# Second and third norm by row half, folded pool bias, and dense unread TensorE products during its waits

## What was changed

The roots and the scaling of the second and third norm are done for one row half at a time, with a root taken ahead of each pair. The pooling bias is multiplied by scale and gate and added to the residual while PE makes the pooling product, and the product is signalled by half. While PE waits it multiplies the identity with four copies of itself (512 columns, f32) into a bank that nobody reads, a fixed number of times after each of several signals. POOL and ACT wait for both halves of the third norm.

```diff
@@ scalar
-            squares(hlat, u_tok, small[:, 12:14], "sq2", "h2")
-            act.wait_ge(S("ms2"), 1)
-            nc.scalar.activation(small[:, 12:14], small[:, 12:14], ACT.Sqrt).then_inc(S("rt2"), 1)
-            act.wait_ge(S("u2_ready"), 1)
+            def half_roots(first_col, n):
+
+                nc.scalar.activation(small[:, 50:51], small[:, 8:9], ACT.Sqrt)
+                squares(hlat, u_tok, small[:, first_col:first_col + 2], f"sq{n}", f"h{n}")
+                for t in range(TT):
+                    col = small[:, first_col + t:first_col + t + 1]
+                    act.wait_ge(S(f"ms{n}"), t + 1)
+                    nc.scalar.activation(col, col, ACT.Sqrt).then_inc(S(f"rt{n}"), 1)
+
+            half_roots(12, 2)
+            act.wait_ge(S("u2_ready"), 2)
...
-            squares(hlat, u_tok, small[:, 16:18], "sq3", "h3")
-            act.wait_ge(S("ms3"), 1)
-            nc.scalar.activation(small[:, 16:18], small[:, 16:18], ACT.Sqrt).then_inc(S("rt3"), 1)
+            half_roots(16, 3)
@@ tensor
-            pe.wait_ge(S("u2_ready"), 1)
+            def keep_busy(spare, name, count, n):
+
+                pe.wait_ge(S(name), count)
+                for _ in range(n):
+                    mm(psum(spare, 4, P), ident, ident.unsqueeze(1).to_broadcast([P, 4, P]), start=True, stop=True)
+
+            keep_busy(6, "piece_used", FFN_UNITS, 3)
+            keep_busy(6, "h2", 1, 3)
+            keep_busy(6, "h2", 2, 2)
+            keep_busy(6, "ms2", 2, 1)
+            keep_busy(6, "u2_ready", 1, 2)
+            pe.wait_ge(S("u2_ready"), 2)
...
-            ins.then_inc(S("pool_pe"), 1)
-            pe.wait_ge(S("u3_ready"), 1)
+                ins.then_inc(S("pool_pe"), 1)
+            keep_busy(3, "h3", 1, 2)
+            keep_busy(3, "h3", 2, 2)
+            keep_busy(3, "ms3", 2, 1)
+            keep_busy(3, "u3_ready", 1, 2)
+            pe.wait_ge(S("u3_ready"), 2)
...
             ins.then_inc(S("logits"), 1)
+            keep_busy(3, "logits", 1, 3)
             pe.wait_ge(S("mask"), 1)
@@ vector
-            norm(small[:, 12:14], 2, bd[:, 0], bd[:, 1], "u2_ready", 1)
+            def half_norm(t, first_col, n, shift, scale, done):
+
+                col = small[:, first_col + t:first_col + t + 1]
+                dve.wait_ge(S(f"sq{n}"), t + 1)
+                ts(col, col, 1.0 / D, EPS, MUL, ADD).then_inc(S(f"ms{n}"), 1)
+                dve.wait_ge(S(f"rt{n}"), t + 1)
+                link(V.reciprocal(col, col))
+                link(stt(u_tok[:, t], hlat[:, t], col, scale, MUL, MUL))
+                link(tt(u_tok[:, t], u_tok[:, t], shift, ADD))
+                dve.sem_inc(S(done), 1)
...
+            half_norm(0, 12, 2, bd[:, 0], bd[:, 1], "u2_ready")
+            half_norm(1, 12, 2, bd[:, 0], bd[:, 1], "u2_ready")
+            link(tt(bd[:, 4], bd[:, 4], Ysb, MUL))
+            for t in range(TT):
+                ins = tt(hlat[:, t], hlat[:, t], bd[:, 4], ADD)
+            link(ins)
             dve.wait_ge(S("rows_c"), 64)
             link(stt(bd[:, 1], bd[:, 1], 1.0, bd[:, 3], ADD, MUL))
-            dve.wait_ge(S("pool_pe"), 1)
-            for j in range(4):
-                link(tt(uq[:, j], bank[4 + j][:, :], half(bd[:, 4], j), ADD))
-                link(tt(uq[:, j], uq[:, j], half(Ysb, j), MUL))
-                link(tt(hq[:, j], hq[:, j], uq[:, j], ADD))
-                if j % 2:
-                    dve.sem_inc(S("h3"), 1)
-            norm(small[:, 16:18], 3, bd[:, 0], bd[:, 1], "u3_ready", 1)
+            for t in range(TT):
+                dve.wait_ge(S("pool_pe"), t + 1)
+                for j in (2 * t, 2 * t + 1):
+                    link(tt(uq[:, j], bank[4 + j][:, :], half(Ysb, j), MUL))
+                    link(tt(hq[:, j], hq[:, j], uq[:, j], ADD))
+                dve.sem_inc(S("h3"), 1)
+            half_norm(0, 16, 3, bd[:, 0], bd[:, 1], "u3_ready")
+            half_norm(1, 16, 3, bd[:, 0], bd[:, 1], "u3_ready")
```

More of the change, by code:

```diff
@@ L444, in _ @@
             pool.wait_ge(S("places"), 1)
-            pool.wait_ge(S("u3_ready"), 1)
+            pool.wait_ge(S("u3_ready"), 2)
             for c in range(2):
@@ L796, in _ @@
             nc.scalar.activation(small[:, 24:26], small[:, 22:24], ACT.Exp).then_inc(S("top_exp"), 1)
-            act.wait_ge(S("u3_ready"), 1)
+            act.wait_ge(S("u3_ready"), 2)
             rows(bd[:, 3], norm_final, "rows_d")
@@ L1426, in _ @@
             half = lambda row, j: row[:, (j % 2) * 512:(j % 2 + 1) * 512]
[L1427 to L1433, removed]
             def low(u, n, loads=None):
@@ L1502, in _ @@
             dve.wait_ge(S("piece_used"), FFN_UNITS)
-            for j in range(4):
-                if j == 0:
-                    dve.wait_ge(S("rows_g"), 16)
-                link(tt(uq[:, j], bank[j][:, :], half(bd[:, 5], j), MUL))
-                link(tt(hq[:, j], hq[:, j], uq[:, j], ADD))
-                if j % 2:
-                    dve.sem_inc(S("h2"), 1)
-            norm(small[:, 12:14], 2, bd[:, 0], bd[:, 1], "u2_ready", 1)
+            def half_norm(t, first_col, n, shift, scale, done):
[7 more added lines that the diff above has]
+                dve.sem_inc(S(done), 1)
@@ new lines, in ffn_out @@
+            def ffn_out(t):
+                for j in (2 * t, 2 * t + 1):
+                    link(tt(uq[:, j], bank[j][:, :], half(bd[:, 5], j), MUL))
+                    link(tt(hq[:, j], hq[:, j], uq[:, j], ADD))
+                dve.sem_inc(S("h2"), 1)
+            dve.wait_ge(S("rows_g"), 16)
+            ffn_out(0)
+            ffn_out(1)
+            half_norm(0, 12, 2, bd[:, 0], bd[:, 1], "u2_ready")
+            half_norm(1, 12, 2, bd[:, 0], bd[:, 1], "u2_ready")
+            link(tt(bd[:, 4], bd[:, 4], Ysb, MUL))
```

## What the kernel has to compute

```python
h_lat = h_lat + g_f * swiglu(modulate(rms_norm(h_lat, norm_ffn[0]), sh_f, sc_f))      # layer 0
u_lat = modulate(rms_norm(h_lat, norm_mix[1]), sh_m, sc_m)                            # second norm
res   = centred pooling residuals of u_lat, one window (2, 4, 8, 16) per 256 columns
y_lat = (einsum('brwgc,gcd->brwgd', res, pool_w) + pool_b) * pool_scale
h_lat = h_lat + g_m * y_lat
h     = modulate(rms_norm(h_lat, norm_ffn[1]), sh_f, sc_f)                            # third norm
logits = h @ router; top 2 of 8 experts, softmax over the two
h_lat = h_lat + g_f * sum_e combine_e * swiglu_e(h)                                   # expert weights: 8 x 3 x 1024 x 3584
```

## Baseline

| what | value |
|---|---|
| time, three runs | 1559.41 us median (1558.23 to 1564.81) |
| the profiled execution | 1561.03 us, span 1559.4 us |
| PE, DVE, ACT busy | 88%, 74%, 59% of the span |
| expert stream, 600 to 1500 us: PE busy | 900.00 of 900 us, granted clock 1.00 |
| expert stream, 600 to 1500 us: DMA share | 0.97 to 0.98 |
| last dense product ends | 491.05 us |
| second norm ready, PE starts | 505.20 us |
| third norm ready, PE starts | 538.04 us |
| first expert product | 572.44 us |

### Profiler output for the unedited kernel

The page is one execution under the profiler, slowest core; times in us unless marked ns, Lnnn a source line. Parts: engine busy times, 40 slices in busy tenths (PEclk is TensorE's granted clock), DMA queues, the critical chain, the costliest instruction groups (busy, mean ns, idle before and its releaser), DMA issues.

```text
span 1559.4 us, 19654 instructions
## 1 busy us (share of the span) xinstructions
PE 1370.4 (88%) x8150; PEld 1114.9 (71%) x8150; DVE 1149.8 (74%) x937; ACT 912.5 (59%) x773; POOL 57.4 (4%) x98
## 2 busy tenths in 40 slices
PE   4587468899994559999999999999999999999991
PEld 2374253599994447888888888888888888888870
DVE  8879701554443519888888888888888888888883
ACT  5583142543431417677677677677767767767761
POOL 0014101100000010000000000000000000000001
PEclk9899789999997759999999999999999999999996
DMA  9968989995551248999999999999999999999962
GB/s 369 169 176 283 243 246 385 385 424 222 200 192 45 84 167 340 376 365 402 373 373 397 379 361 401 378 375 395 374 368 398 377 374 396 374 374 386 376 251 96
DMA packets 96658, 493.13 MB, mean 316 GB/s; under 512 B 20097, under 2 KB 31617, under 8 KB 43057
## 3 DMA queue, kind: packets, MB, share of 16 engines
q1 hardware_dynamic: 74320, 451.35, 76.1%
q10 hardware_dynamic: 15056, 18.35, 4.5%
q0 software_dynamic: 7184, 22.08, 3.7%
HBM read 471.85 MB, written 19.90 MB: 315 GB/s over the span
## 4 chain that ended last, share of the span: by engine, by line
PE 82%; DVE 6%; DMA 4%; ACT 3%; issue 2%; ACTq 2%; POOL 1%; SPq 0%; DVEq 0%; POOLq 0%
PE bank L1171 13%; PE bank L1175 13%; PE bank L1172 13%; PE bank L1198 6%; PE bank L1199 6%; PE bank L1203 6%; PE bank L1079 3%; PE bank L1080 3%; PE bank L1084 3%; ACT s_mem L489 2%; PE bank L1183 2%; PE bank L1048 1%; PE bank L1106 1%; PE bank L1107 1%; PE bank L1112 1%
## 5 line engine op out<-in xcount | busy, mean ns | idle before, releaser
L1438 DVE TENSOR_TENSOR w_lo<-weight_ring,w_hi 128x2048 fp32r<-128x2048 f32 x369 | 824.2, 2287 | 76.6 <-ACT w_hi L703 76.1
L703 ACT ACTIVATE w_hi<-weight_ring 128x2048 fp32r<-128x2048 f32 x369 | 685.7, 1915 | 56.6 <-PE bank L1203 55.7
L1171 PE MATMUL bank<-w_hi,x_hi 128*128 128x512 f32 x896 | 355.4, 397 | 1.4 <-DVE x_lo L1588 1.4
L1172 PE MATMUL bank<-w_hi,x_lo 128*128 128x512 f32 x896 | 350.1, 391 | 0.0
L1175 PE MATMUL bank<-w_lo,x_hi 128*128 128x512 f32 x896 | 240.3, 390 | 1.2 <-DVE w_lo L1438 1.2
L1175 PEld LDWEIGHTS bank<-w_lo,x_hi 128*128 128x128 f32 x896 | 168.6, 188 | 37.0 <-DVE w_lo L1438 1.7
L1171 PEld LDWEIGHTS bank<-w_hi,x_hi 128*128 128x128 f32 x896 | 168.8, 188 | 35.7 <-DVE x_lo L1588 1.8
L1172 PEld LDWEIGHTS bank<-w_hi,x_lo 128*128 128x128 f32 x896 | 169.0, 189 | 33.6
L1198 PE MATMUL bank<-w_hi,h_hi 128*128 128x512 f32 x448 | 175.1, 391 | 1.4 <-DVE h_lo L1583 1.4
L1199 PE MATMUL bank<-w_hi,h_lo 128*128 128x512 f32 x448 | 174.4, 389 | 0.0
L815 ACT ACTIVATE late_mem<-bank 128x512 f32<-128x512 f32 x56 | 33.5, 599 | 189.0 <-PE bank L1175 189.0
(11 more groups left out here) (251 smaller groups left out, 1163.4 us busy)
## 6 DMA issues: line engine op xcount, KB each, us to landing
weight_ring<-e_gate SPq DMA_DIRECT2D x112, 1024.0 KB, 7.2
weight_ring<-e_up SPq DMA_DIRECT2D x112, 1024.0 KB, 8.0
weight_ring<-e_down SPq DMA_DIRECT2D x112, 1024.0 KB, 7.0
s_mem<-ada_w SPq DMA_DIRECT2D x48, 1024.0 KB, 10.6
weight_ring<-w_gate SPq DMA_DIRECT2D x11, 1024.0 KB, 9.2
weight_ring<-w_up SPq DMA_DIRECT2D x11, 1024.0 KB, 9.3
weight_ring<-w_down SPq DMA_DIRECT2D x11, 1024.0 KB, 4.9
expert_rows<-late_mem POOLq DMA_DIRECT2D x1, 8192.0 KB, 66.2
```

The source lines that it names most:

```text
L703: nc.scalar.activation(w_hi[:, u % NPIECE], ring[:, u % NSLOT], ACT.Copy).then_inc(S("high"), 1)
L1171: mm(dst, x_hi[:, 4 * half + k, 0:P], wh[:, k], start=half == 0 and k == 0, stop=False)
L1172: mm(dst, x_lo[:, 4 * half + k, 0:P], wh[:, k], start=False, stop=False)
L1438: tt(w_lo[:, u % NPIECE], ring[:, u % NSLOT], w_hi[:, u % NPIECE].bitcast(F32), SUB).then_inc(S("low"), 1)
```

## On the chip

Change in run time: -0.66%.

| | before | changed |
|---|---|---|
| median (lowest to highest) | 1562.0 us (1556.89 to 1566.44, 20 runs) | 1550.61 us (1544.16 to 1559.1, 20 runs) |
| ratio, 95% interval | | 0.9934 (0.9921 to 0.9947) |
| profiled execution, time and span | 1561.03 us, 1559.4 us | 1553.09 us, 1551.5 us |
| end of the dense stage to the first expert product | 81.39 us | 70.90 us |
| first expert product to the end | 986.96 us | 986.33 us |

The account below looks back on a forecast made before the run. A chain of waits between the last dense product and the expert stream was taken as the bound. Savings of 5.8 + 0.6 - 0.4 + 2.0 + 2.0 + 0.8 = 10.8 us gave 1549.0 us, range 1545.0 to 1553.5.

Parts of the forecast that it names:

- DVE's passes behind the pooling product: Between pooling product and third norm: twelve DVE passes after the whole product become eight, four overlapping it; 5.8 us saved.
- the third norm's added trip: At the third norm: one more small round trip to ACT, with no table load to lose; 0.4 us lost.
- Second norm: a table load less, a round trip more: At the second norm: loses its 1.28 us table load, gains a second small trip to ACT; 0.6 us saved.
- The pooling residual product at full clock: Product after the second norm: takes about 7 us instead of 8.94 if unread products hold the clock; 2.0 us saved.
- Router stage: Transposes and router behind the third norm: full clock would save more than 4 us, DVE's conversions allow 2.0 at most.
- Ranking at a higher clock: Ranking after the router's logits: a higher clock gives up to 1 us, entered in the sum as 0.8 us.
- The clock may fall in the longer gaps: Longer waits: if the clock falls, unread products take double time, standing up to 2 us in front of real work.
- The opposite case: Expert stream, roughly 1000 us: added TensorE activity lowers the clock granted later, 1.5% less costs 15 us; slower, chance 0.03.

## Afterwards

### Why the prediction was right, with one term too large and one rightly sized for a partly wrong reason

The forecast was 1549.0 us, from a saving of 10.8 us off 1559.41 us, the median of three runs. Twenty runs put the kernel before at 1562.0 us, so the timed saving was 11.4 us, and the forecast lay 1.6 us too low because its start lay 2.6 too low. Measured: 1550.61 us, 0.66% faster (ratio 0.9934, interval 0.9921 to 0.9947). In the traces the stretch from the end of the dense stage to the first expert product fell from 81.39 to 70.90 us, 10.49 us, and what follows it stayed (986.96 and 986.33 us). So the saving was right in size, though its terms missed by up to 0.44 us each, in both directions.

**The main cause is DVE's shorter work between the pooling product and the third norm**, 23.22 us before and 17.62 after. It was unchanged (17.61 and 17.62 us) with all unread products taken out, and went with them alone back to 23.22 us. With the bias pass alone put back it was 20.15 us: 2.53 us come from the folded bias, the rest from starting at the first half of the product, less the added trip. The whole change without the unread products kept 8.4 to 8.5 of the 10.49 us.

- *DVE's passes behind the pooling product: 5.8 us saved, less 0.4 us for the third norm's added trip.* 5.60 us together against 5.4: right. The last pass ended 2.9 us behind the product instead of 8.9, and the norm behind it took 7.54 us instead of 7.15. The bias work fitted into DVE's wait as said.
- *Second norm: a table load less, a round trip more, 0.6 us.* 0.70 us, right. The load stood at 1.28 us on the path before and now runs ahead of the last dense products. The Trainium skill (ScalarE: Activation LUTs, What ACT_TABLE_LOAD costs) gives about 1283 ns for the load at any table set. The trace agrees at 1.28 us. To a switch of sets the section adds a drain of about 1380 ns; in the trace of the kernel before, ACT's instruction ahead of the load ended at 498.22 us and the root behind it began at 499.52, 1.30 us for all, so no such time lay on this path, and the measurement decides.
- *The pooling residual product at full clock: 2.0 us.* Its stage fell from 9.62 to 7.86 us, 1.76 us. It was 9.52 and 9.54 us in the two traces without the unread products and 7.86 with them alone, so this term is the clock's.
- *Router stage: at most 2.0 us, since DVE's four conversions come first.* 2.16 us, and the bound is real: with the conversions moved behind the choice of experts, and the router product at full clock in that trace (3.74 us), the stage fell from 9.33 to 7.30 us, 4.2 below before, as the forecast's "more than 4" without that bound had it. What was wrong is who gets the credit. The forecast gave it to the held clock; without any unread product the stage took 9.34 and 9.33 us, because the clock rose by itself during the last transposes and the router product ended just before the conversions. The saving is there with either part of the change and can't be had twice. Why the clock rose there and stayed at 0.50 in the kernel before, whose PE had been idle for 16.04 us instead of 10.44, isn't settled.
- *Ranking at a higher clock: 0.8 us.* **This term was too large**: the time from the copy of the logits to the first row sent out fell from 7.70 to 7.34 us, by 0.36 us only. The ranking itself ran faster, but in the changed kernel's trace the three unread products behind the logits ran partly at half clock, 4.62 us, and ended after the mask was written (545.26 us); the ranking began at 546.07 us. With the unread products alone, on the old chain, they ended before the mask, and this time fell by 1.03 us, to 6.67. The forecast named this way of losing time, products at half clock in front of real work, but took nothing off for it here.
- *The clock may fall in the longer gaps.* True in some executions. In the changed kernel's trace it held through the 2.37 us idle stretch before the second norm. In two kernels with the same code up to there, one with the bias pass put back and one with the conversions moved, it fell behind that stretch, and the time from the dense stage's end to the pooling residual product was 14.76 and 14.75 us instead of 13.45. In the second of them the same happened before the third norm, at 1.0 us. In that kernel the three stages from the dense stage's end to PE's start behind the third norm took 41.10 us, more than the 40.58 us with no unread products at all; the changed kernel's own trace has 38.93. With five unread products instead of two in that stretch, so that PE didn't idle, the clock held and the stages took 13.45 and 17.62 us, in one trace. How often it happens isn't known from three traces; it is a part of the spread of the times at most.
- *The opposite case, a lower clock in the expert stream.* It didn't come: the granted clock was 1.00 from 600 to 1500 us before and after, and that stretch and all behind it took 985.75 to 987.10 us in all eight traces.

The first 4 us of the pooling residual product ran at a granted clock of 0.53 after 14 us of idle PE, and at 1.00 with the unread products before it. The Trainium skill (TensorE: Matmul & The Clock Gate, What's actually happening) has the throttled state as the default, and activity releases it. The traces agree. The same code gave 13.45 us in one execution and 14.75 in another. The same section says that the watch is free-running, so that the same kernel can come out differently from one execution to the next. The two times fit that, though the phase itself isn't in the traces.

### What to carry to other kernels

Where a chain crosses engines, count first the passes that one engine makes after the last input arrives: folding a constant into an earlier wait and signalling halves gave 5.6 us here, the third norm's added trip included, and it held to 0.01 us in four of the five traces that had both (in the fifth, unread products at half clock took back 1.0). Unread products to hold the clock gave about 2 us more in the traces, too little for the timed runs to tell apart (ratios 0.9941 without and 0.9934 with them, the intervals overlapping), and in one trace they cost 0.5 us up to the third norm where they were to save. Size them to end well before the signal they wait for at half clock too, since they stand in front of the real work when the clock falls. When two parts of a change shorten the same stage down to the same floor, their separate gains don't add (8.5 and 5.1 us against 10.5 together), so try each alone before crediting either.

### What the runs showed of the hardware

- Products of 8 output columns kept PE busy and didn't always hold its clock: it fell within the router product in six of the seven traces that began it at 1.00, in one of these only in the last 0.2 us. In the changed kernel's router product the granted clock was 1.00 over the first 1.6 us and 0.50 from 539 us on, with PE busy throughout; the product took 5.18 us there, 3.74 where the clock stayed, and 7.00 where it was half throughout.
- An idle stretch of 2.37 us between dense products was followed by a fall to half clock in two of three traces of the same code: 1.00 up to 504 us, 0.50 from 505 us on in one of them.
- Without unread products the clock rose from 0.50 to 1.00 during the last of 16 transposes in two traces (10.44 us of idle PE before them), and stayed at 0.50 over the same transposes and the router product in one (16.04 us of idle). Why isn't settled.
- Four indirect sends of rows took 2.48, 1.83, 1.88 and 1.90 us of POOL while DVE converted pieces and 1 MB ring reloads were issued, instead of 1.04, 0.98, 0.96 and 0.96 with DVE idle and the reloads landed; the first was slow before any reload moved (DMA share 0.00). POOL then waited 11.34 us for them to land instead of 3.37.
